# Reading a transposed matrix back in four wider transfers, and moving a small state product one step earlier, in an 8-core hybrid attention/retention kernel

**Trace summary.** One profiled execution on the slowest core, in us unless ns is written; L12 is line 12 of the kernel. 1 busy time (PEld: TensorE's weight loads), 2 busy tenths in 40 slices (PEclk: granted clock), 3 DMA queues, 4 the chain that ended last, 5 costly groups with the idle time before them and its releaser, 6 DMA issues.

```text
span 749.7 us, 13199 instructions; the slowest of 8 cores (743.4 to 749.7 us)
## 1 busy us (share of the span) xinstructions
PE 736.6 (98%) x5573; PEld 723.8 (97%) x5573; DVE 346.2 (46%) x714; ACT 206.1 (27%) x402; POOL 116.0 (15%) x151
## 2 busy tenths in 40 slices
PE   9899999999999999999999999999999999999996
PEld 8799999999999999999999989999999999999996
DVE  4855504045678453244484845747535234331012
ACT  4831101012323122213354434443433301110000
POOL 0344314130000012001024215033120000000000
PEclk9999999999999999999999999999999999999999
DMA  8981433475222693295034446253547998888850
GB/s 230 307 237 53 115 119 119 141 207 168 75 64 66 207 295 107 82 270 158 29 112 128 135 94 179 81 150 110 182 149 238 285 307 276 289 283 289 287 207 30
DMA packets 36794, 128.53 MB, mean 171 GB/s; under 512 B 5096, under 2 KB 5672, under 8 KB 36736
## 3 DMA queue, kind: packets, MB, share of 16 engines
q1 hardware_dynamic: 30384, 109.01, 46.5%
q0 software_dynamic: 5632, 16.74, 7.6%
q10 hardware_dynamic: 720, 1.95, 0.9%
HBM read 120.00 MB, written 7.68 MB: 170 GB/s over the span
## 4 chain that ended last, share of the span: by engine, by line
PE 84%; DMA 6%; DVE 5%; POOL 2%; ACT 1%; issue 1%; SPq 0%; DVEq 0%; ACTq 0%
PE psum L1443 40%; PE psum L1460 19%; PE psum L1688 8%; PE psum L1611 8%; DMA x<-in_x_t 2%; DMA moved<-turns 2%; PE psum L1561 2%; PE psum L1756 2%; DVE rs L975 1%; DMA out_state<-state 1%; PE psum L1694 1%; POOL moved L618 1%; PE psum L1737 1%; DMA turns<-turned 1%; PE psum L1738 1%
## 5 line engine op out<-in xcount | busy, mean ns | idle before, releaser
L1460 PE MATMUL psum<-h,wk 128*128 128x384 f32 (+1 forms) x576 | 97.4, 329 | 0.0
L1460 PEld LDWEIGHTS psum<-h,wk 128*128 128x128 f32 x576 | 96.6, 188 | 0.6
L1688 PE MATMUL psum<-wv,h 128*128 128x256 f32 (+1 forms) x768 | 95.5, 284 | 0.3 <-DVE v L1236 0.3
L1688 PEld LDWEIGHTS psum<-wv,h 128*128 128x128 f32 x768 | 93.6, 188 | 0.6 <-DVE v L1236 0.6
L1443 PE MATMUL psum<-h_own,ring 128*128 128x136 f32 x656 | 78.8, 279 | 0.0
L1443 PEld LDWEIGHTS psum<-h_own,ring 128*128 128x128 f32 x656 | 77.4, 190 | 0.5 <-ACT rs L704 0.4
L1460 PE MATMUL psum<-h,w_hi 128*128 128x384 f32 (+1 forms) x288 | 70.7, 329 | 0.0
L1460 PEld LDWEIGHTS psum<-h,w_hi 128*128 128x128 f32 x288 | 50.5, 188 | 0.5 <-issue 0.4
L1460 PE MATMUL psum<-h,w_lo 128*128 128x384 f32 (+1 forms) x144 | 47.1, 327 | 0.0
L1611 PE MATMUL psum<-s_hi,hf_hi 128*128 128x384 f32 (+1 forms) x128 | 40.5, 317 | 0.0
L1611 PE MATMUL psum<-s_hi,hf_lo 128*128 128x384 f32 (+1 forms) x128 | 39.6, 310 | 0.0
(11 more groups left out here) (287 smaller groups left out, 1224.1 us busy)
## 6 DMA issues: line engine op xcount, KB each, us to landing
ring<-in_w_common SPq DMA_DIRECT2D x71, 512.0 KB, 5.1
ring<-in_w_ret SPq DMA_DIRECT2D x66, 512.0 KB, 5.8
late<-in_w_common SPq DMA_DIRECT2D x54, 512.0 KB, 5.2
turns<-turned POOLq DMA_DIRECT2D x10, 512.0 KB, 3.0
moved<-turns POOLq DMA_DIRECT2D x40, 128.0 KB, 4.1
x<-in_x_t SPq DMA_DIRECT2D x7, 544.0 KB, 14.5
hf<-in_x_rows SPq DMA_DIRECT2D x6, 576.0 KB, 3.8
table<-in_table POOLq DMA_DIRECT2D x4, 512.0 KB, 5.2
```

Source lines behind the costliest of these rows:

```text
L1460: last = mm(out, a[:, c, :], mem["h"][:, b, c, t0:t0 + w], start=(c == 0 and m == 0), stop=(c == DC - 1 and m == 2))
L1688: last = mm(bank(b, n), mem["h"][:, k, c, t * P:(t + 1) * P], mem["wv"][:, a, c, 0:n], start=(c == 0 and m == 0), stop=(c == DC - 1 and m ...
```

**Starting point.**

- time, median of 3 runs: 750.72 us (750.62 to 770.82)
- time of the profiled execution: 751.48 us
- its span on the slowest core (core 1): 749.7 us
- spans of the 8 cores: 743.4 to 749.7 us
- granted TensorE clock, by core: 0.996 to 0.998
- PE busy: 736.6 us (98%)
- DVE, ACT, POOL busy: 346.2, 206.1, 116.0 us (46%, 27%, 15%)
- DMA `turns<-turned`: 10 issues of 512 KB, median 3.0 us from issue to landing
- DMA `moved<-turns`: 40 issues of 128 KB, median 4.1 us

**Task.**

```python
# FoX, prompt: 16 heads x 64, one block of 128 queries against up to 1024 keys
s = jnp.einsum('bqhd,bkhd->bhqk', qi, k) * scale
s = s + (ci[..., :, None] - c_t[:, :, None, :])
s = jnp.where(kpos[None, :] <= qpos[:, None], s, -jnp.inf)
p = jax.nn.softmax(s, axis=-1)
o = jnp.einsum('bhqk,bkhd->bqhd', p, v)

# retention: 4 heads, key dim 256, value dim 512, with the old state of the sample stream
s = jnp.einsum('bnhk,bmhk->bhnm', qf, kf) * decay[None]
o = jnp.einsum('bhnm,bmhv->bnhv', s, vf) + jnp.einsum('bnhk,hn,bhkv->bnhv', qf, q_dec, state)
```

**Modification.** Two parts. First, `turned` and `moved` of both heads of a pair become four slots of one tile `raw`, with the two `moved` in adjacent slots (1 for the second head, 2 for the first), and the two heads are stored in `turns` in the order of the slots. One transfer then reads one 32-partition band for both heads: four reads of 256 KB instead of eight of 128 KB. For the first head the high and low parts of `probs0` change places, and the readers of bank 7 follow. Second, the product with the old retention state, which came between the third head's sample scores and the fourth head's second keys, is now issued ahead of the third head's scores; VectorE's copy of its result moves with it, and the order of uses of the shared banks is renumbered.

```diff
 def b_scores(i):
-    return B_SCORES + 3 * i + GATES[i][0] + (i == HR - 1)
+    return B_SCORES + 3 * i + GATES[i][0] + (i >= HR - 2)
...
-B_OLD = b_sample(HR - 2) + 1
+B_OLD = b_gate(GATES[HR - 3][1] - 1) + 1
...
-    place("turned1", [P, SEQ]); place("moved1", [P, SEQ])
+    place("raw", [P, 4, SEQ])
     at[0] = base
-    place("e", [P, 2, SEQ])
-    probs_at = at[0]
-    place("turned0", [P, SEQ]); place("moved0", [P, SEQ])
-    at[0] = probs_at
-    place("probs0", [P, 2, QUARTERS, TILES, QUARTER], F32R)
+    place("e", [P, 2, SEQ]); place("probs0", [P, 2, QUARTERS, TILES, QUARTER], F32R)
...
-    turned = lambda a: mem["turned1" if a else "turned0"]
-    moved = lambda a: mem["moved1" if a else "moved0"]
-    probs_flat = lambda a, m: probs(a)[:, m].rearrange("p i t n -> p (i t n)")
+    part = lambda a, m: m if a else 1 - m
+    turned = lambda a: mem["raw"][:, 0 if a else 3, :]
+    moved = lambda a: mem["raw"][:, 2 - a, :]
+    probs_flat = lambda a, m: probs(a)[:, part(a, m)].rearrange("p i t n -> p (i t n)")
...
             for a in range(2):
                 pool.wait_ge(e_turned, 2 * k + a + 1)
-                pool.dma_start(turns[k, a], turned(a)[:]).then_inc(e_stored, 16)
+                pool.dma_start(turns[k, 1 - a], turned(a)).then_inc(e_stored, 16)
             pool.wait_ge(e_stored, 32 * (k + 1))
-            for a in range(2):
-                blocks = turns[k, a].rearrange("(i q) (j n) -> j q i n", i=QUARTERS, j=QUARTERS)
-                for j in range(QUARTERS):
-                    pool.dma_start(moved(a)[quarter(j)].rearrange("q (i n) -> q i n", i=QUARTERS), blocks[j]).then_inc(e_moved, 16)
+            blocks = turns[k].rearrange("s (i q) (j n) -> j q s i n", i=QUARTERS, j=QUARTERS)
+            for j in range(QUARTERS):
+                pool.dma_start(mem["raw"][quarter(j), 1:3, :].rearrange("q s (i n) -> q (s i) n", i=QUARTERS), blocks[j])\
+                    .then_inc(e_moved, 16)
...
-                        act.wait_ge(e_moved, 2 * 16 * QUARTERS * (MOVED.index(p) + 1))
+                        act.wait_ge(e_moved, 16 * QUARTERS * (MOVED.index(p) + 1))
...
@@ VectorE, retention
         for i in range(HR - 1):
             weigh(i)
             weigh_sample(i)
-            if i == HR - 2:
+            products(i + 1)
+            gates(i)
+            if i == HR - 3:
                 wait_done(dve, U_ST[-1])
                 nc.vector.tensor_copy(mem["old_rows"][:], bank(shared(B_OLD), VW)).then_inc(bank_free, 1)
-            products(i + 1)
-            gates(i)
...
@@ TensorE, retention
         for i in range(HR - 1):
             scores(i)
             sample_scores(i)
-            if i == HR - 2:
-                old_state()
             keys(i + 1, 1)
...
             gates(i)
             if i + 2 < HR:
                 keys(i + 2, 0)
+            if i == HR - 3:
+                old_state()
```

More of the change, by code:

```diff
@@ L470, in build @@
     probs = lambda a: mem["probs1" if a else "probs0"]
-    turned = lambda a: mem["turned1" if a else "turned0"]
-    moved = lambda a: mem["moved1" if a else "moved0"]
-    probs_flat = lambda a, m: probs(a)[:, m].rearrange("p i t n -> p (i t n)")
+    part = lambda a, m: m if a else 1 - m
+    turned = lambda a: mem["raw"][:, 0 if a else 3, :]
+    moved = lambda a: mem["raw"][:, 2 - a, :]
+    probs_flat = lambda a, m: probs(a)[:, part(a, m)].rearrange("p i t n -> p (i t n)")
     def probs_turned(a, m, t0):
-        return probs(a)[:, m, :, t0:t0 + 4, :].rearrange("p i t n -> p t i n")
+        return probs(a)[:, part(a, m), :, t0:t0 + 4, :].rearrange("p i t n -> p t i n")
     LAST_Y = U_VS[HR - 1][NV - 1]
@@ L893, in _ @@
                     if p in MOVED and n == MOVE_BEHIND:
-                        act.wait_ge(e_moved, 2 * 16 * QUARTERS * (MOVED.index(p) + 1))
+                        act.wait_ge(e_moved, 16 * QUARTERS * (MOVED.index(p) + 1))
                         for a in range(2):
-                            nc.scalar.activation(probs_flat(a, 0), moved(a)[:], ACT.Copy).then_inc(p_rounded, 1)
+                            nc.scalar.activation(probs_flat(a, 0), moved(a), ACT.Copy).then_inc(p_rounded, 1)
                     entry_hi(g, t)
@@ L906, in _ @@
                 act.wait_ge(o_ready, 2 * p)
-            nc.scalar.activation(mem["o_part"][:], bank(7).rearrange("p (a m n) -> p a m n", a=2, m=2)[half(1), :, 0, :], ACT.Copy)\
+            nc.scalar.activation(mem["o_part"][:], bank(7, 2 * P, P)[half(1)].rearrange("p (a n) -> p a n", a=2), ACT.Copy)\
                 .then_inc(o_crossed, 1)
@@ L1321, in _ @@
                     dve.wait_ge(e_scaled, 2 * p + a + 1)
-                    nc.vector.transpose(turned(a)[:].rearrange("p (j t n) -> p t j n", j=QUARTERS, n=QUARTER), mem["e"][:, a, :])\
+                    nc.vector.transpose(turned(a).rearrange("p (j t n) -> p t j n", j=QUARTERS, n=QUARTER), mem["e"][:, a, :])\
                         .then_inc(e_turned, 1)
@@ L1336, in _ @@
                             dve.wait_ge(p_rounded, SPLITS[p] + a + 1)
-                            nc.vector.tensor_tensor(probs_flat(a, 1), moved(a)[:], probs_flat(a, 0).bitcast(F32), ALU.subtract)\
+                            nc.vector.tensor_tensor(probs_flat(a, 1), moved(a), probs_flat(a, 0).bitcast(F32), ALU.subtract)\
                                 .then_inc(p_split, 1)
@@ L1344, in _ @@
             dve.wait_ge(o_crossed, p + 1)
-            parts = bank(7).rearrange("p (a m n) -> p a m n", a=2, m=2)[half(0)]
-            nc.vector.tensor_tensor(mem["o_part"][:], parts[:, :, 1, :], mem["o_part"][:], ALU.add).then_inc(o_stepped, 1)
+            parts = bank(7).rearrange("p (b n) -> p b n", n=P)[half(0)]
+            nc.vector.tensor_tensor(mem["o_part"][:], parts[:, 0:4:3, :], mem["o_part"][:], ALU.add).then_inc(o_stepped, 1)
             dve.wait_ge(o_stepped, p + 1)
             for a in range(2):
-                nc.vector.tensor_tensor(mem["o_fox"][half(a), p, 0:OWN_P], parts[:, a, 0, :], mem["o_part"][:, a, :], ALU.add)\
+                nc.vector.tensor_tensor(mem["o_fox"][half(a), p, 0:OWN_P], parts[:, 1 + a, :], mem["o_part"][:, a, :], ALU.add)\
                     .then_inc(o_ready, 1)
```

**Outcome.** Run time went down by 0.58%.

The changed kernel takes 747.61 us (median of 6 runs, 746.71 to 747.85); the kernel before, timed beside it, 751.72 us (median of 6, lowest 750.42). The ratio is 0.9942, with a 95% interval of 0.9923 to 0.996: faster by 3.0 to 5.8 us.

The account below looks back on a forecast made before the run. The prediction took TensorE to bound the kernel, busy for 736.6 of 749.7 us. It summed 750.7 - 0.5 (moved product) - 1.2 (wider reads) = 749.0 us, with a range of 748.0 to 750.5 us.

Parts of the forecast that it names:

- TensorE bounds the kernel, so either part can give only the idle time of TensorE that it removes.: Whole kernel: TensorE is busy for 736.6 of 749.7 us, so only removed TensorE idle time counts as gain.
- The reads end 1.2 us of the 1.9 us that the slowest core waits.: TensorE's waits for the moved probabilities, 1.7 us in one pair: issuing the last read 2.2 us sooner gains 1.2 us.
- The other pairs have slack and give nothing.: Pairs of heads other than the one with the 1.7 us wait: the wider reads gain nothing there.
- The old state's product, moved to where its bank is free, gives 0.5 us.: Product with the old retention state: its 0.50 us wait for VectorE to empty the scores' bank goes, gaining 0.5 us.
- The way to end slower: wider reads take longer than two narrow ones and land later.: Reads in each pair: landing 1 us or more later makes pairs with small slack wait too, about 751.7 us.

**Why the forecast had the sign right and the size wrong.**

The forecast was 749.0 us, in a range of 748.0 to 750.5, as the time before (750.7 us) less 0.5 us for the moved product and 1.2 us for the wider reads. Measured were 747.61 us, below that range.

**Main cause.** The change makes the kernel faster because GpSimd issues four reads instead of eight for each pair of heads. An issue takes it 0.55 us for 128 KB and 0.59 us for 256 KB, so the last read is issued 2.0 us sooner (4.38 against 2.36 us for all of them). That ends nearly all of TensorE's waits for the turned probabilities, and with them the half-speed clock that followed the longest: on the slowest core 1.72 us of idle time and 1.67 us behind it. With the four reads alone the kernel took 746.83 us against 751.21 us before; with eight reads in the new memory layout it took 750.88 us, the same as before within the noise. The Trainium skill, "DMA: Bandwidth & Descriptors", section "Anatomy of one DMA — SWDGE (gpsimd) path", says of descriptor generation that "You can emit a lot of descriptors before the incremental cost shows up"; these traces agree, with 0.55 and 0.59 us.

**TensorE bounds the kernel, so either part can give only the idle time of TensorE that it removes.** This is the step that failed: it put the cost behind a wait at nothing. On the slowest core TensorE waited 1.72 us for the probabilities, and then its granted clock fell to a mean of 0.63 for four microseconds. The product and the scores behind it took 5.41 us instead of the 3.74 us that they take with no wait: 1.67 us more, nearly as much again as the idle time, 1.56 us of it by the slow clock. The row with the product's 2.75 us was among those that the forecast was made from and was read only for its wait; sixteen of these matmuls take 2.1 to 2.2 us elsewhere in the trace. When the reads were held back so that TensorE waited 6.25 us on the mean in two pairs, the same stretch took 6.02 us on the mean; when TensorE was given 6.7 us of needless matmuls to do in that time, it took at most 3.85 us and the profiled time fell from 765.0 to 762.7 us, more work in less time. The Trainium skill, "TensorE: Matmul & The Clock Gate", section "HAM oscillation — how this bites in real kernels", describes a kernel in which the matmuls behind each wait for data start at the lower clock, a cost on top of the wait. Its waits are 3 to 5 us; in this case's traces the clock also fell behind one of 1.72 us.

**The reads end 1.2 us of the 1.9 us that the slowest core waits.** Too cautious: the wait fell from 1.9 to 0.2 us. The doubt was whether the last landing was set by bytes rather than by issues. The last issue came 2.0 us sooner and the rounding could start 2.35 us sooner after the first issue (9.49 against 11.84 us). Over all eight cores and the two pairs with waits that stretch fell by 1.9 us on the mean, about what the issues give; the rest on that core is spread (9.6 to 11.8 us from core to core before). With this term at its measured 1.7 us and the 1.67 us behind the wait added, the reads come to 3.4 us instead of 1.2 us; the keys behind that pair in fact started 3.55 us sooner.

**The other pairs have slack and give nothing.** Right for pairs 1, 3 and 5, and wrong for the kernel as a whole, because it looked at one core only. In the same trace of the kernel before core 0 waited 1.48 us in pair 4, core 7 0.71 and 1.13 us in pairs 2 and 4, core 3 0.96 and 1.01 us. The time is that of the slowest of eight cores, and which core that is changes from run to run. The kernel before took between 750.1 and 753.6 us in the executions compared, the changed kernel between 746.7 and 747.9 us. With the four reads alone the mean span of the eight cores fell by 2.1 us and the slowest core's by 4.1 us.

**The old state's product, moved to where its bank is free, gives 0.5 us.** Right in mechanism: the idle 0.50 us ahead of it was there on all eight cores and is gone on all of them. On the slowest core the keys behind it started at 147.18 us before and at 147.08 after, although that core had started its matmuls 0.29 us later: 0.39 us net. With the move alone the kernel took 750.93 us against 752.12 us, a ratio of 0.999 (0.9971 to 1.0008), which neither shows nor excludes 0.5 us.

**The way to end slower: wider reads take longer than two narrow ones and land later.** Not met. The median time from issue to landing did grow, from 4.1 to 5.4 us a read, but there are half as many, and the last lands sooner.

Whether a wait of around 2 us lets the clock fall isn't settled by its length, and what settles it stays open. In the three profiled kernels with eight reads there were nine waits of 1.7 to 2.7 us; the clock fell behind five (1.72, 1.73, 2.11, 2.17, 2.71 us) and not behind four (1.72, 1.96, 1.98, 2.21 us), nor behind any of 1.49 us or less. Where 24 needless matmuls were done at the start of a longer wait, it stayed up behind the 3.41 us that were left on one core and fell behind 2.65 us on the same core in another pair. So the 1.67 us are what such a wait can cost, not what each one costs.

**What to carry to other kernels.**

Price a wait of TensorE, where TensorE is the bound, at its idle time plus what the matmuls behind it take over their usual length. Look for that in the rows themselves: the same matmuls with a longer duration, the granted clock below 1 in the windows behind. Where GpSimd issues a row of transfers that must all land before anything goes on, fewer and wider ones can end sooner: here by 1.9 us, nearly the issue time of the four that were saved (2.0 us). In a program on eight cores read the wait on every core, since the slowest one sets the time and isn't the same in each run.

**What the runs showed of the hardware.**

- When the four reads were held back by some 5 us, TensorE waited 6.25 us on the mean. On core 0 they took 11.3 us from the first issue to their use where they had taken 8.55 us; the DMA engines were busy at a share of 1.05 in the four microseconds from 436 us on, and at 1.03 from 428 us on in the changed kernel. The Trainium skill, "DMA: Bandwidth & Descriptors", section "Issuing engines are not separate DMA queues", says that transfers of all issuing engines interleave on the same 16 engines; the trace agrees in so far as GpSimd's reads and SyncE's weight loads were under way together. That the loads made the reads late is likely and not shown.
- From the start of the product of probabilities and values to the next keys it takes 3.73 to 3.74 us in the changed kernel where there was no wait, and 3.82 to 3.87 us behind listed waits of 0.17 to 3.41 us with the clock at 1.00. So having waited costs 0.1 us besides, whatever the length.
- Needless matmuls in place of a wait made the kernel with the held reads faster: 13.4 us of them, and 2.3 us less on the mean span, by one profiled execution of each.
